# The MLP's first two norms of each layer begun inside the attention's last block

## The edit

The first two norms of the MLP in each layer start in the attention's last block. Their squares go to VectorE, part by part, at steps 22 to 25 and 30 to 37 of the block's 48; their sums go to bank 7 after steps 28 and 40; their roots run on ScalarE after steps 29 and 41, between exponentials. In the tail, the first norm's 8 scalings alternate with the X updates of the last block; the second norm's scalings and shifts stand at the head of the MLP, ahead of the first job's ReLUs. From the third norm on the order stays.

```diff
@@ -131,6 +131,11 @@
             if qi + 1 < len(order):
                 for at, st in zip((23, 25, 29, 31, 33, 35, 41, 43), q_steps(order[qi + 1])):
                     side[at] = st
+            else:
+                for c in range(8):
+                    side[22 + c // 2] = side.get(22 + c // 2, []) + [("nsq", 0, c)]
+                    side[30 + c] = [("nsq", 1, c)]
+                side.update({28: ("nsum", 0), 29: ("nroot", 0), 40: ("nsum", 1), 41: ("nroot", 1)})
         else:
             side = {4: ("qn", 1, 2), 5: ("tr", 0, 0), 6: ("qn", 1, 3), 7: ("tr", 0, 1)}
         for ji, job in enumerate((bi, h, g) for h in range(8) for g in range(ng)):
@@ -139,15 +144,16 @@
             if len(pend) > 2:
                 pv(pend.pop(0))
             if ji in side:
-                out.append(side[ji])
+                out += side[ji] if isinstance(side[ji], list) else [side[ji]]
     last = order[-1]
-    out += [("wa", last, 0), ("wa", last, 1)]
+    out += [("wa", last, 0), ("wa", last, 1), ("np", 0), ("np", 1)]
     pv(pend.pop(0))
     out += [("wa", last, 2)]
     pv(pend.pop(0))
     out += [("wa", last, 3), ("wa", last, 4), ("tr", last, 3)]
-    out += [("wb", last, oc) for oc in range(5)]
-    return out + [("w", last, 5), ("norm",), ("w", last, 6), ("w", last, 7)]
+    for oc in range(6):
+        out += [("wb" if oc < 5 else "w", last, oc), ("np", oc + 2)]
+    return out + [("w", last, 6), ("w", last, 7)]
 
 
 def build_nc():
@@ -1495,9 +1501,11 @@
 
     LAST_W = (1, 2, 3, 4, 5, 6, 7, 5)
 
-    def side_key(st):
-
-        return q_key(st) if st[0] in ("qa", "qn") else ("x", *st[1:]) if st[0] == "w" else st
+    def side_free(l, st):
+
+        if st[0] == "nsum":
+            return ln_done.at(*ahead(l, st[1]))
+        return at_dve.at(l, *(q_key(st) if st[0] in ("qa", "qn") else ("x", *st[1:]) if st[0] == "w" else st))
 
     def pe_att(pe, l):
         pe_kv(pe, l)
@@ -1507,9 +1515,9 @@
         order = qorder(l)
         jobs, heads, side = [], [], None
         for st in att_steps(l):
-            if st[0] in ("qa", "qn", "tr") or st[0] == "w" and st[1] != order[-1]:
+            if st[0] in ("qa", "qn", "tr", "nsum") or st[0] == "w" and st[1] != order[-1]:
                 if side:
-                    pe.wait_ge(*at_dve.at(l, *side_key(side)))
+                    pe.wait_ge(*side_free(l, side))
                 side = st
             if st[0] in ("qa", "qn"):
                 pe_q(pe, l, st, 7)
@@ -1573,8 +1581,8 @@
                                     mixm[order.index(bi) % 2][:, k, 0:n], start=k == 0, stop=k == 3)
                 if st[0] != "wa":
                     ins.then_inc(*side_pe.tick(l, "w", bi, oc))
-            elif st[0] == "norm":
-                pe_norm_block(pe, ahead(l, 0))
+            elif st[0] == "nsum":
+                pe_norm_block(pe, ahead(l, st[1]))
 
     def act_att(act, l):
         act_kv(act, l)
@@ -1592,9 +1600,8 @@
                 act.activation(out=PT[c % 3][:, :].rearrange("p (a i) -> p a i", a=3)[:, 0:nt, 0:n],
                                in_=scores_at(c % 2, nt, n), func=AF.Exp,
                                scale=SCALE_MLA).then_inc(*p_done.tick(l, bi, h, g))
-        act.wait_ge(*at_dve.at(l, "qn", qorder(l)[-1], 3))
-        act_norm_squares(act, ahead(l, 0))
-        act_norm_root(act, ahead(l, 0))
+            elif st[0] == "nroot":
+                act_norm_root(act, ahead(l, st[1]))
         act_norm_shift(act, ahead(l, 0))
 
     def dve_att(dve, l):
@@ -1630,8 +1637,16 @@
                 bi, oc = st[1:]
                 dve.wait_ge(*side_pe.at(l, "w", bi, oc))
                 xupdate(dve, l, 2, oc, bi, LAST_W[oc] if bi == order[-1] else 7).then_inc(*at_dve.tick(l, "x", bi, oc))
-            elif st[0] == "norm":
-                dve_norm_block(dve, ahead(l, 0))
+            elif st[0] == "nsq":
+                bi = ahead(l, st[1])[2]
+                if st[2] == 0:
+                    dve.wait_ge(*(ss_done.at(*ahead(l, 0)) if st[1] else at_dve.at(l, "qn", order[-1], 3)))
+                    dve.wait_ge(*at_dve.at(l, "x", bi, 7))
+                ins = dve.tensor_tensor(out=m_sq[:, st[2], 0:BLK[bi][1]], in0=xblk(st[2], bi), in1=xblk(st[2], bi), op=ALU.mult)
+                if st[2] == 7:
+                    ins.then_inc(*sqv_done.tick(l, st[1]))
+            elif st[0] == "np":
+                dve_norm_block(dve, ahead(l, 0), (st[1],))
 
 
     def mlp_jobs(l):
@@ -1697,12 +1712,14 @@
         i = norm_seq().index(key) % 2
         if key[:2] == (0, 0):
             return n_sq, n_rs[i], n_tf, 7
-        return m_sq, m_rs[i], m_tf, 0 if key in (ahead(0, 0), ahead(1, 0)) else 7
+        return m_sq, m_rs[i], m_tf, 7
 
     def pe_norm_block(pe, key):
         n = BLK[key[2]][1]
         sq, _, _, b = norm_bufs(key)
-        pe.wait_ge(*sq_done.at(*key))
+        l = key[0]
+        early = [ahead(l, 0), ahead(l, 1)] if l < 2 else []
+        pe.wait_ge(*(sqv_done.at(l, early.index(key)) if key in early else sq_done.at(*key)))
         if norm_prev(key):
             pe.wait_ge(*ln_done.at(*norm_prev(key)))
         for c in range(8):
@@ -1784,6 +1801,8 @@
                     pe.wait_ge(*w1_in[g % 3].at(l, g))
                 if g == 0:
                     pe.wait_ge(*h_done.at(l, 1, bi, 7))
+                if k == 1:
+                    pe.wait_ge(*at_dve.at(l, "x", last, 7))
                 for f in range(4):
                     if u >= 6:
                         pe.wait_ge(*uses[u - 6])
@@ -1794,9 +1813,7 @@
                                         start=c == 0, stop=c == 7)
                     ins.then_inc(*ff1_done.tick(l, g, bi, f))
                     u += 1
-                    if f == 1 and ahead(l, k + 1):
-                        if k == 0:
-                            pe.wait_ge(*at_dve.at(l, "x", last, 7))
+                    if f == 1 and k and ahead(l, k + 1):
                         pe_norm_block(pe, ahead(l, k + 1))
             if 1 <= k <= len(jobs):
                 g, bi = jobs[k - 1]
@@ -1817,9 +1834,9 @@
 
     def act_mlp(act, l):
         jobs = mlp_jobs(l)
-        act_norm_squares(act, ahead(l, 1))
+        act_norm_shift(act, ahead(l, 1))
         for k in range(len(jobs) + 2):
-            key = ahead(l, k + 1)
+            key = ahead(l, k + 1) if k else None
             if k < len(jobs):
                 g, bi = jobs[k]
                 n = BLK[bi][1]
@@ -1847,6 +1864,7 @@
     def dve_mlp(dve, l):
         jobs = mlp_jobs(l)
         dve.wait_ge(*mod_set.at(l, 5))
+        dve_norm_block(dve, ahead(l, 1))
         for k in range(len(jobs) + 2):
             if l == 0 and k == len(jobs) - 4:
                 dve_ret_values(dve, 1)
@@ -1864,7 +1882,7 @@
                     dve.wait_ge(*relu_done.at(l, g, bi, f))
                     dve.tensor_tensor(out=h1[k % 2][:, f, 0:n], in0=rl[f % 2][:, 0:n], in1=rl[f % 2][:, 0:n],
                                       op=ALU.mult).then_inc(*h1_done.tick(l, g, bi, f))
-                    if f and ahead(l, k + 1):
+                    if f and k and ahead(l, k + 1):
                         dve_norm_block(dve, ahead(l, k + 1), (2 * f - 2, 2 * f - 1))
             if 1 <= k <= len(jobs):
                 g, bi = jobs[k - 1]
@@ -1875,8 +1893,6 @@
                     if g:
                         dve.wait_ge(*x2_done.at(l, g - 1, bi, oc))
                     xupdate(dve, l, 5, oc, bi, bank_of(l, k, 1, oc)).then_inc(*x2_done.tick(l, g, bi, oc))
-            elif ahead(l, k + 1):
-                dve_norm_block(dve, ahead(l, k + 1), (6, 7))
             if behind(l, k - 2):
                 dve_norm_block(dve, behind(l, k - 2))
 
```

More of the change, by code:

```diff
@@ L325, in build_nc @@
     ada_mm, mod_set, a_set = sig("ada_mm"), sig("mod_set"), sig("a_set")
-    sq_done, ss_done, ln_done, rs_done = sig("sq_done"), sig("ss_done"), sig("ln_done"), sig("rs_done")
+    sqv_done, sq_done, ss_done, ln_done, rs_done = sig("sqv_done"), sig("sq_done"), sig("ss_done"), sig("ln_done"), sig("rs_done")
     tf_done, h_done = sig("tf_done"), sig("h_done")
```

## What the kernel has to compute

```python
def rmsnorm(x, g):
    xf = x.astype(jnp.float32)
    y = xf * lax.rsqrt(jnp.mean(xf * xf, axis=-1, keepdims=True) + EPS)
    return (y * g.astype(jnp.float32)).astype(x.dtype)

def modulate(h, shift, scale):
    return h * (1.0 + scale) + shift

def sq_relu_mlp(h, w1, w2):
    return jnp.square(jax.nn.relu(h @ w1)) @ w2
...
        x = x + g1 * ox
        x = x + g2 * sq_relu_mlp(modulate(rmsnorm(x, norm_mlp[l]), sh2, sc2), w_ff1[l], w_ff2[l])
```

## Baseline

| what | value |
|---|---|
| time, median of 3 runs | 2298.07 us (2281.3 to 2338.34) |
| profiled execution: its own time | 2284.22 us |
| profiled execution: span of the slowest core | 2282.7 us (cores 2271.5 to 2282.7) |
| TensorE busy | 2013.5 us, 88% of the span |
| VectorE busy | 1234.8 us, 54% |
| ScalarE busy | 1080.3 us, 47% |
| chain that ended last, by engine | PE 58%, ACT 22%, DVE 8%, issue 7%, DMA 4% |
| chain that ended last, largest lines | L1793 20%, L1811 19%, L1592 17% |

### Profiler output for the unedited kernel

One profiled execution on the slowest core, in us unless ns is written; L12 is line 12 of the kernel. 1 busy time (PEld: TensorE's weight loads), 2 busy tenths in 40 slices (PEclk: granted clock), 3 DMA queues, 4 the chain that ended last, 5 costly groups with the idle time before them and its releaser, 6 DMA issues.

```text
span 2282.7 us, 42055 instructions; the slowest of 8 cores (2271.5 to 2282.7 us)
## 1 busy us (share of the span) xinstructions
PE 2013.5 (88%) x15126; PEld 1051.8 (46%) x15126; DVE 1234.8 (54%) x2054; ACT 1080.3 (47%) x1213; POOL 72.2 (3%) x123
## 2 busy tenths in 40 slices
PE   0688896999979999999995989879999799999996
PEld 0344553555544555555542545435555344444442
DVE  1577545333236666566665687333332476666667
ACT  1633236999986111111145232479999731111123
POOL 0010100000000000000000000000000000000000
PEclk9899997999999999999997999979999899999998
DMA  9322862000234443335020015210010412222004
GB/s 198 124 38 41 134 111 56 16 7 4 41 44 69 75 75 53 55 56 103 14 29 8 20 29 83 64 27 16 6 31 14 74 28 44 40 38 37 1 1 147
DMA packets 82182, 117.08 MB, mean 51 GB/s; under 512 B 5792, under 2 KB 42272, under 8 KB 81984
## 3 DMA queue, kind: packets, MB, share of 16 engines
q0 software_dynamic: 57536, 74.32, 21.2%
q1 hardware_dynamic: 24448, 40.08, 6.1%
HBM read 175.60 MB, written 8.39 MB: 81 GB/s over the span
## 4 chain that ended last, share of the span: by engine, by line
PE 58%; ACT 22%; DVE 8%; issue 7%; DMA 4%; SPq 0%; ACTq 0%; DVEq 0%; POOL 0%; POOLq 0%
PE psum L1793 20%; PE psum L1811 19%; ACT PT L1592 17%; DMA wada<-w_ada 4%; PE psum L1137 3%; PE psum L828 2%; PE psum L1529 2%; PE psum L1709 2%; DVE tmpf L1768 2%; ACT H L1745 2%; PE psum L616 2%; PE psum L1233 2%; PE psum L1572 1%; ACT sq L1723 1%; PE psum L1545 1%
## 5 line engine op out<-in xcount | busy, mean ns | idle before, releaser
L361 DVE SCALAR_TENSOR_TENSOR X<-psum,modT,X 128x512 f32<-128x512 f32 (+1 forms) x720 | 497.2, 717 | 130.5 <-PE psum L1572 81.9
L1592 ACT ACTIVATE PT<-psum 128x1536 bf16<-128x1536 f32 (+1 forms) x392 | 526.9, 1472 | 20.1 <-PE psum L1529 13.5
L1793 PE MATMUL psum<-H,W 128*128 128x512 bf16 (+1 forms) x2304 | 493.0, 373 | 29.5 <-ACT H L1745 29.5
L1811 PE MATMUL psum<-h,W 128*128 128x512 bf16 (+1 forms) x2304 | 488.0, 370 | 15.7 <-DVE X L361 8.7
L1833 ACT ACTIVATE rl<-psum 128x512 f32<-128x512 f32 (+1 forms) x288 | 164.4, 573 | 662.9 <-PE psum L1793 652.7
L1793 PEld LDWEIGHTS psum<-H,W 128*128 128x128 bf16 x2304 | 227.2, 99 | 281.6 <-issue 44.8
L1865 DVE TENSOR_TENSOR h<-rl 128x512 bf16<-128x512 f32 (+1 forms) x288 | 189.6, 662 | 308.2 <-ACT rl L1833 308.2
L1811 PEld LDWEIGHTS psum<-h,W 128*128 128x128 bf16 x2304 | 225.8, 98 | 265.7 <-issue 24.9
L1529 PE MATMUL psum<-qTh,kTm 96*128 96x512 bf16 (+1 forms) x1168 | 319.6, 382 | 29.5 <-ACT PT L1592 22.1
L1545 PEld LDWEIGHTS psum<-vaug,PT 128*128 128x128 bf16 x4640 | 191.7, 98 | 107.6 <-issue 27.8
L1545 PE MATMUL psum<-vaug,PT 128*128 128x66 bf16 x4640 | 206.3, 194 | 2.9 <-DVE mixt L1619 0.4
(11 more groups left out here) (162 smaller groups left out, 1478.6 us busy)
## 6 DMA issues: line engine op xcount, KB each, us to landing
W<-w_ff POOLq DMA_DIRECT2D x32, 1024.0 KB, 13.4
wada<-w_ada POOLq DMA_DIRECT2D x12, 2048.0 KB, 28.2
X<-xT SPq DMA_DIRECT2D x4, 2048.0 KB, 22.0
rq<-ropeM SPq DMA_DIRECT2D x16, 512.0 KB, 5.4
outT<-ost SPq DMA_DIRECT2D x32, 256.0 KB, 2.3
rope<-ropeR SPq DMA_DIRECT2D x12, 512.0 KB, 4.1
kTm<-kpe SPq DMA_DIRECT2D x16, 144.0 KB, 6.0
Wvf<-w_in_ext SPq DMA_DIRECT2D x2, 1024.0 KB, 8.1
```

The lines of the kernel that those rows point to most:

```text
L361: return dve.scalar_tensor_tensor(out=xblk(oc, bi), in0=bank(b, 0, 128, 0, n), scalar=mod(l, gvi, oc, int(bi == 0)), in1=xblk(oc, bi), op0 ...
L1592: act.activation(out=PT[c % 3][:, :].rearrange("p (a i) -> p a i", a=3)[:, 0:nt, 0:n], in_=scores_at(c % 2, nt, n), func=AF.Exp, scale=SCA ...
L1793: ins = pe.matmul(bank(u % 6, 0, 128, 0, n), W1[g % 3][:, c, f * 128:(f + 1) * 128], H[:, c, t0:t0 + n], start=c == 0, stop=c == 7)
L1811: ins = pe.matmul(bank(u % 6, 0, 128, 0, n), W2[g % 3][:, f, oc * 128:(oc + 1) * 128], h1[(k - 1) % 2][:, f, 0:n], start=f == 0, stop=f == 3)
```

## A guess before measuring

ScalarE was taken to bound the attention's last block. Earlier starts of 21 us, minus 2 for the third norm and 8 for sums and roots, save 11 us from between 2284 and 2298: 2278 us, range 2262 to 2296.

## Timing with the edit

Run time stayed within half a per cent, down by 0.49%.

Over 17 runs of each kernel the median fell from 2282.18 to 2271.64 us; the ratio is 0.9951 with a 95% interval of [0.9933, 0.9968], about 11 us less. (Comparisons leave out runs in which a die was disturbed, so a ratio need not be the quotient of two medians.) The profiled execution after the change took 2269.96 us; its cores span 2260.6 to 2268.4 us, against 2271.5 to 2282.7 before.

A forecast was written before the change was run, and what follows sets the result against it.

The forecast's parts named there:

- The time, 11 us saved, 2278 us: Whole kernel: 11 us saved from a start between 2284 and 2298 us, giving 2278 us; 0.94 for within 2%.
- The second MLP block starts 21 us earlier in all: Attention's tail into the MLP: second block near 1799 instead of 1810.46 in layer 1, 675.5 instead of 685.0 in layer 0.
- the first block comes 3.6 us sooner in layer 1: Layer 1, start of the MLP: the first block was to start near 1789 instead of 1792.35 us.
- the alternating parts: Layer 1's tail: twelve alternating pieces of 0.69 us from 1779.82, then a last shift, before the first MLP block.
- The squares cost nothing on VectorE: Attention's last block: squares move to a VectorE that idles there and should cost nothing.
- The sums and roots between the exponentials cost the block 8 us: Attention's last block, on ScalarE: sums and roots of two norms cost 4.6 us in layer 1, about 3.4 in layer 0.
- The roots: Attention's last block: a pair of roots takes an estimated 1.4 us of ScalarE.
- The sum's wait: Attention's last block: ScalarE waits an estimated 0.9 us for a sum.
- The third norm gives back 1 us in each layer: MLP: the third norm's squares, now behind eight shifts on ScalarE, give back an estimated 1 us per layer.
- The strongest way to the other side: Block's exponentials lose rhythm, third norm's wait takes back the early start: near 2305 us; 0.03 for over 2% slower.

## Afterwards

### Why the prediction was right

The main cause: the second norm of each layer no longer begins inside the first MLP block. With both norms early, TensorE went from the first to the second MLP block in 8.0 and 8.9 us (layers 0 and 1) instead of 15.5 and 17.4, 16.0 us less in the two layers: 11.2 us of waiting for the second block's shift are gone, and 4.2 us of the second norm's sum have left the place between the first block's products. With the first norm alone early that way stayed at 14.7 and 17.2 us and the kernel took as long as before (ratio 1.0003 [0.9993, 1.0013]), although TensorE's wait for the shift before the MLP's first product had already fallen from 29.5 to 18.7 us: 4.9 us of that went to the attention's block and 6.3 us to the output projection, which then waited for the X updates that alternate with the norm's parts. With both early the wait is 7.9 us. The second norm alone early was not run, so the runs do not show whether the first norm's early start is needed for the gain. Against the gain stands a price of 12.0 us in the attention's last block.

Point by point:

- *The time, 11 us saved, 2278 us.* Measured about 11 us (ratio 0.9951) and 2271.64 us. The saving was right; the absolute figure lies 6 us high, since it started between the profiled 2284 and a median of three runs, 2298, and 17 runs gave 2282.18.
- *The second MLP block starts 21 us earlier in all (11.5 us in layer 1, 9.5 in layer 0).* Right. From the last exponential to the second MLP block it was 12.1 and 9.9 us less. Within that the first block comes 3.6 us sooner in layer 1 (forecast 3.3): the alternating parts took 0.66 us each, a little less than the 0.69 assumed.
- *The squares cost nothing on VectorE.* Right: with them alone moved the ratio is 1.0006 [0.9996, 1.0016]. The same run shows that ScalarE's relief from the squares is not a cause of the gain.
- *The sums and roots between the exponentials cost the block 8 us (4.6 in layer 1, 3.4 in layer 0).* Too small: it paid 12.0 (6.9 and 5.1). This is the term that was mis-sized. The roots were right (1.31 us a pair, 0.90 for the half-wide one; forecast 1.4 for a pair). The sum's wait was put at 0.9 us; it measured 1.33 and 1.70 us in layer 1, and 0.68 and 1.62 in layer 0. A sum holds TensorE for 1.72 us, the half-wide one for 0.87 (from its start to the next score product), while the exponentials come every 1.34; by these numbers TensorE could spare 0.0 to 0.4 us, and ScalarE waited for the rest. With the same sums cut into four pieces of two products, 0.43 us each, a piece cost 0.12 us and layer 1's first sum 0.35 instead of 1.33. Why a second sum costs nearly its whole length is not shown; both sums stand one step behind transposes. The second miss is the clock, which the prediction did not hold: while roots and the wait for a sum keep the exponentials away, TensorE idles 0.36 and 1.46 us in layer 1, and then its granted clock fell to its lower level, 1.2 GHz (0.58 of full speed over the next stretch of 4 us), on seven of the eight cores in each layer. In layer 1 the block took 72.4 us on the core without a fall, 73.3 with one and 74.3 with two; in layer 0 71.0 without and 71.8 with one. An estimate from these lengths: 2.2 of the 12.0 us, 1.4 in layer 1 and 0.8 in layer 0. The Trainium skill, TensorE: Matmul & The Clock Gate, "A second HAM failure mode: psum-queue depth-cycling", reports a kernel whose TensorE idles briefly between groups of products, so often that the clock swings between its two levels; by that report the fall belongs to the change, and the trace agrees in so far as no core's clock fell inside this block before it.
- *The third norm gives back 1 us in each layer.* The wait was there, the loss mostly not: its sum waited 1.50 and 1.91 us for ScalarE's squares behind the eight shifts (slowest core, layers 0 and 1). But in the kernel before, the clock was at its lower level in the second block, behind the long wait for it. From that block's first product to the third norm's sum it was 5.1 us (layer 0) and 5.4 us (layer 1) before, with slowed products, and 5.1 and 5.0 us after, with the sum's wait instead. Behind the second block's start layer 1 gained 0.7 us in all, and layer 0 lost 1.2. In layer 0 the third MLP block met a clock at its lower level on four of six cores; behind the second block's start these lost 2.4 us, and the other two gained 1.2. Windows of the slowest core after the change show it (stretch, length, busy us and count of TensorE's products and weight loads, VectorE, ScalarE and GpSimd, granted clock, DMA share, GB/s):

```profile
690.00:696.00 6.00, 2.87 (x13) 1.44 (x14) 5.45 (x12) 4.85 (x5) 0.00 (x0) 0.74 1.05 171
696.00:703.00 7.00, 7.00 (x26) 2.78 (x24) 1.39 (x2) 3.21 (x4) 0.00 (x0) 0.73 1.07 177
703.00:716.00 13.00, 12.58 (x59) 5.56 (x58) 11.86 (x18) 10.56 (x13) 0.00 (x0) 1.00 0.41 69
```

  The block's first 16 products start at 694.16 and run through the stretches of 0.74 and 0.73: they took 6.36 us, where 16 of the same size take 3.6 at full clock (5.15 on the same core before the change, whose clock was low there for a shorter time).
- *The strongest way to the other side: the rhythm breaks for longer than the pieces' own times and the third norm takes back the start, 2305 us.* The first half of it happened, but by 4 us only; the second did not.

The sum thus came out as forecast in part by luck, because its misses met: the block paid 4.0 us more than was allowed for, while the starts gave 22.0 instead of 21 and the third norm with the clock behind it cost 0.5 instead of 2. That leaves 9.5 us where the change acts. Of what is missing to the measured 11, 0.6 us lie in stretches that the change does not touch (the mean span of the cores fell by 10.1), and the rest is between that mean and the slowest core; neither is explained.

### What to carry to other kernels

Moving a stage's preparation into the stage before pays by the waits that vanish minus what the pieces cost on that stage's bound, and both are read in steps: here a sum that holds TensorE, an engine that is nearly the bound, for 1.72 us cost the block 1.3 to 1.7 us in one step, and layer 1's first one 0.35 us in four pieces; so cut a piece to the size of the step's spare time. Look for the wait behind the first one: here the first norm's early start alone bought no time that the runs show, since the X updates and the block's price took it up and the next wait stayed; both together bought about 11 us. The Trainium skill, Perfetto Trace Analysis, "Optimization Strategy", says that interleaving stretches whose most-contended engine differs may improve performance; the trace agrees, at 22.0 us of earlier start for 12.0 us of price.

### What the hardware showed that was not expected

TensorE's granted clock fell to its lower level after idle times of only 0.36 and 1.46 us between score products (0.58 of full speed over the next 4 us), at the same place of the block on seven of eight cores, and a fall cost the block 0.8 to 1.0 us. The same idle times do not always end so: they stand on all eight cores, also on the one without a fall, and at the second pair of roots in layer 1 (0.37 and 1.47 us) a fall followed on three of the eight only, and 0.36 and 1.04 us at layer 0's first, half-wide pair on none. Where the roots were moved three exponentials from the block's end, the fall met the output projection, and its cost moved to the tail: 15.2 us from the last exponential to the MLP on the cores where the clock fell, 13.5 where it did not.
